# The first expert selection moved into the stepped front of a decoder kernel, and the sample's probabilities into other buffers

### What is the reference?

```python
def peer(h, w_q, subkeys, u_tab, v_tab):
    ...
        q = (xb @ w_q).reshape(blk, PEER_HEADS, 2, PEER_DHALF)
        s = jnp.einsum('thpd,hpkd->thpk', q, subkeys, preferred_element_type=jnp.float32)
        s1, i1 = lax.top_k(s[:, :, 0], PEER_TOPK)
        s2, i2 = lax.top_k(s[:, :, 1], PEER_TOPK)
        cand = (s1[..., :, None] + s2[..., None, :]).reshape(blk, PEER_HEADS, PEER_TOPK * PEER_TOPK)
        cidx = (i1[..., :, None] * PEER_NKEYS + i2[..., None, :]).reshape(blk, PEER_HEADS, PEER_TOPK * PEER_TOPK)
        top_s, sel = lax.top_k(cand, PEER_TOPK)
        idx = jnp.take_along_axis(cidx, sel, axis=-1)
        g = jax.nn.softmax(top_s, axis=-1)
        a = jnp.einsum('td,thkd->thk', xb, u_tab[idx], preferred_element_type=jnp.float32)
        wgt = (g * jax.nn.gelu(a, approximate=False)).astype(xb.dtype)
        return jnp.einsum('thk,thkd->td', wgt, v_tab[idx])
...
        def attend_sample(q, k, v, lam):
            DB = q.shape[0]
            pk = cache_k[l][page_table].reshape(DB, past_len, ATT_HEADS, 2, ATT_DH)
            pv = cache_v[l][page_table].reshape(DB, past_len, ATT_HEADS, ATT_VD)
            ...
            return diff_attend(q, k_all, v_all, pos_s, k_pos_s, lam)
```

### What does the change do?

The first selection becomes 14 steps at the end of the front's list, six of its small steps in each. The 44 steps of the sample attention are spread over 88 steps instead of 74. So that the selection and the sample attention can be alive together, the sample's probabilities leave the buffers `scores` and `scores_rest` for `w_columns` and for one buffer that joins `x2_then_y`, `y_gated` and `gate2`. The zeroing of `w_columns` moves behind the sample attention, the constants of the selection are loaded with the others, and the load of the first scores no longer waits for the sample attention's end.

```diff
+SEL_STEPS = 14
...
-    FRONT = spread(every("att", 0) + every("mix", 0), every("satt", 0))
+    FRONT = spread(every("att", 0) + every("mix", 0) + every("sel", 0), every("satt", 0))
...
-        prob_sample = [sb(n, [P, HP * NKEYS + NDEC]) for n in ("scores", "scores_rest")]
-        sc, rest = [n[:, 0:HP * NKEYS].rearrange("p (n c) -> p n c", c=NKEYS) for n in prob_sample]
-        q = prob_sample[0][:, 0:HP * NKEYS]
+        sc, rest = [sb(n, [P, HP, NKEYS]) for n in ("scores", "scores_rest")]
+        q = sc[:].rearrange("p n c -> p (n c)")
...
-        xy, yg = sb("x2_then_y", [P, D]), sb("y_gated", [P, D])
-        g2 = sb("gate2", [P, D])
+        xyg = sb("x2_then_y_and_gate2", [P, 3, D])
+        xy, yg, g2 = [xyg[:, n, :] for n in range(3)]
...
+        prob_sample = [wcol[:, 0:PAST + NDEC], xyg[:].rearrange("p n d -> p (n d)")[:, 0:PAST + NDEC]]
         sprob, vnew = prob_sample, hrow[0:NDEC, 0, :]
...
                 sp.dma_start(sgn[:, 0:2], g.map_sign).then_inc(s_c, 16)
+                sp.dma_start(iota[:], g.iota16.broadcast_to([P, TOPK])).then_inc(s_c, 16)
...
-                background = {"att": att, "mix": mix}
-                for kind, p, k in FRONT:
-                    if kind != "satt":
-                        background[kind](p, k)
-                filled(sp, ("so", 4 * NSEQ - 1))
-                for b in range(2):
-                    sp.wait_ge(s_sst2[b], 16 * H * NSEQ // 2)
-
...
-                load_scores(0)
-                sp.dma_start(iota[:], g.iota16.broadcast_to([P, TOPK])).then_inc(s_in, 16)
+
+                def pick_first(p, k):
+                    if k == 0:
+                        load_scores(0)
+                background = {"att": att, "mix": mix, "sel": pick_first}
+                for kind, p, k in FRONT:
+                    if kind != "satt":
+                        background[kind](p, k)
+                filled(sp, ("so", 4 * NSEQ - 1))
+                for b in range(2):
+                    sp.wait_ge(s_sst2[b], 16 * H * NSEQ // 2)
+
                 cols = slice(5 * D, 6 * D)
-                sp.dma_start(g2[:], g.mod[0:1, cols].broadcast_to([P, D])).then_inc(s_in, 16)
+                sp.dma_start(g2, g.mod[0:1, cols].broadcast_to([P, D])).then_inc(s_in, 16)
                 load_h2(0)
                 load_h2(1)
...
                 nc.gpsimd.memset(eps[:], EPS).then_inc(s_eps, 1)
-                nc.gpsimd.memset(wcol[:], 0.0).then_inc(s_zero, 1)
...
                 for b in range(2):
                     pool.wait_ge(s_sst2[b], 16 * H * NSEQ // 2)
+                nc.gpsimd.memset(wcol[:], 0.0).then_inc(s_zero, 1)
...
-                background = {"att": att, "mix": mix, "satt": satt}
-                for kind, p, k in FRONT:
-                    background[kind](p, k)
-
                 def gate_exp(f):
                     r = rows(f)
                     act.wait_ge(s_df, f + 1)
                     nc.scalar.activation(best[0:r], best[0:r], ACT.Exp).then_inc(s_ex, 1)
+
+                def pick_first(p, k):
+                    if k == 11:
+                        gate_exp(0)
+                background = {"att": att, "mix": mix, "satt": satt, "sel": pick_first}
+                for kind, p, k in FRONT:
+                    background[kind](p, k)
...
-                background = {"att": att, "mix": mix, "satt": satt}
-                for kind, p, k in FRONT:
-                    for quarter in range(TICK):
-                        background[kind](p, k, quarter)
-                dve.wait_ge(s_in, 32)
-
...
+                def pick_first(p, k, quarter):
+                    for i in range(6 * k + 3 * quarter // 2, 6 * k + 3 * (quarter + 1) // 2):
+                        select(0, i)
+                background = {"att": att, "mix": mix, "satt": satt, "sel": pick_first}
+                for kind, p, k in FRONT:
+                    for quarter in range(TICK):
+                        background[kind](p, k, quarter)
+                dve.wait_ge(s_in, 16)
+
...
-                for i in range(STEPS):
-                    select(0, i)
                 turned_experts(0)
```

More of the change, by code:

```diff
@@ L507 @@
 SATT_STEPS = 4 * NSEQ + 12
+SEL_STEPS = 14
 def every(kind, p):
-    n = {"att": lambda: att_steps(p), "mix": lambda: MIX_STEPS, "satt": lambda: SATT_STEPS}[kind]()
+    n = {"att": lambda: att_steps(p), "mix": lambda: MIX_STEPS, "satt": lambda: SATT_STEPS, "sel": lambda: SEL_STEPS}[kind]()
     return [(kind, p, k) for k in range(n)]
@@ L744, in tail_phase @@
         s_vr = [g.sem(f"g_v_rows{j}") for j in range(RV)]
-        NCONST = 16 * 12
+        NCONST = 16 * 13
         def filled(eng, unit):
@@ L910, in load_scores @@
                     sp.dma_start(q[0:rows(f), :], g.sc[f * P:f * P + rows(f), :]).then_inc(s_scl, 16)
-                load_scores(0)
-                sp.dma_start(iota[:], g.iota16.broadcast_to([P, TOPK])).then_inc(s_in, 16)
+                def pick_first(p, k):
[8 more added lines that the diff above has]
+                    sp.wait_ge(s_sst2[b], 16 * H * NSEQ // 2)
                 cols = slice(5 * D, 6 * D)
-                sp.dma_start(g2[:], g.mod[0:1, cols].broadcast_to([P, D])).then_inc(s_in, 16)
+                sp.dma_start(g2, g.mod[0:1, cols].broadcast_to([P, D])).then_inc(s_in, 16)
                 load_h2(0)
                 load_h2(1)
-                sp.dma_start(xy[:], g.x2[0:P, :]).then_inc(s_x, 16)
+                sp.dma_start(xy, g.x2[0:P, :]).then_inc(s_x, 16)
                 sp.dma_start(g.o_gv, g.z[NP:NT, ZGV:ZGV + D]).then_inc(s_res, 16)
@@ L922, in store_y @@
                     if d < PT:
-                        sp.dma_start(g.y_p[d * P:(d + 1) * P, :], xy[:]).then_inc(s_st, 16)
+                        sp.dma_start(g.y_p[d * P:(d + 1) * P, :], xy).then_inc(s_st, 16)
                     else:
@@ L931, in next_x2 @@
                     if d + 1 < PT:
-                        sp.dma_start(xy[:], g.x2[(d + 1) * P:(d + 2) * P, :]).then_inc(s_x, 16)
+                        sp.dma_start(xy, g.x2[(d + 1) * P:(d + 2) * P, :]).then_inc(s_x, 16)
                     if d + 1 == PT:
@@ L1273, in _ @@
                 background = {"att": att, "mix": mix, "satt": satt}
-                for kind, p, k in FRONT:
+                for kind, p, k in [step for step in FRONT if step[0] != "sel"]:
                     background[kind](p, k)
@@ L1429, in satt @@
                         act.wait_ge(s_snb, s + 1)
-                        nc.scalar.activation(sprob[s % 2][:], sprob[s % 2][:], ACT.Exp, bias=snb[:, s % 2:s % 2 + 1], scale=SCALE,
+                        nc.scalar.activation(sprob[s % 2], sprob[s % 2], ACT.Exp, bias=snb[:, s % 2:s % 2 + 1], scale=SCALE,
                                              accum_out=sse[:, s % 2:s % 2 + 1]).then_inc(s_se, 1)
@@ L1475, in columns @@
                         nc.scalar.activation(dst, w_sT[:], ACT.Copy).then_inc(s_wc, 1)
-                gate_exp(0)
                 for t in range(TILES + 1):
@@ L1684, in satt @@
                                 taken(dve, ("ss", 4 * s + grp))
-                            nc.vector.tensor_reduce(sst[:, s % 2:s % 2 + 1], sprob[s % 2][:], AX.X, ALU.max, negate=True).then_inc(s_snm, 1)
+                            nc.vector.tensor_reduce(sst[:, s % 2:s % 2 + 1], sprob[s % 2], AX.X, ALU.max, negate=True).then_inc(s_snm, 1)
                         if quarter == 2:
@@ L1890, in result @@
                         dve.wait_ge(s_g2, 16 * NSEQ)
-                    nc.vector.tensor_tensor(yg[:], ps_y[:], g2[:], ALU.mult).then_inc(s_gy, 1)
+                    nc.vector.tensor_tensor(yg, ps_y[:], g2, ALU.mult).then_inc(s_gy, 1)
                     dve.wait_ge(s_gy, t + 1)
-                    nc.vector.tensor_tensor(xy[:], yg[:], xy[:], ALU.add).then_inc(s_y, 1)
+                    nc.vector.tensor_tensor(xy, yg, xy, ALU.add).then_inc(s_y, 1)
                 def pack_sample():
```

### Where does the old version spend its time?

The page is one execution under the profiler, slowest core; times in us unless marked ns, Lnnn a source line. Parts: engine busy times, 40 slices in busy tenths (PEclk is TensorE's granted clock), DMA queues, the critical chain, the costliest instruction groups (busy, mean ns, idle before and its releaser), DMA issues.

```text
span 4729.3 us, 47123 instructions
## 1 busy us (share of the span) xinstructions
PE 2937.0 (62%) x16545; PEld 1767.8 (37%) x16545; DVE 2537.5 (54%) x5693; ACT 582.1 (12%) x1203; POOL 2676.6 (57%) x2513
## 2 busy tenths in 40 slices
PE   3888999897883575877375644555434434533344
PEld 1666777665663562444143422323201112200000
DVE  2884060242214896897675448466467456567311
ACT  1111151232110012333000100000000000000000
POOL 2222322134321567777677668677677777777675
PEclk7899999878887787888687867777656666655666
DMA  7223221589974999999999999999999999999998
GB/s 275 93 86 140 78 100 62 194 301 356 357 282 161 365 379 411 382 374 398 412 409 419 419 419 363 409 416 416 412 380 416 403 404 403 410 401 387 349 371 300
DMA packets 468719, 1550.14 MB, mean 328 GB/s; under 512 B 51638, under 2 KB 108407, under 8 KB 453084
## 3 DMA queue, kind: packets, MB, share of 16 engines
q0 software_dynamic: 351376, 1271.99, 68.7%
q1 hardware_dynamic: 116268, 262.92, 14.7%
q10 hardware_dynamic: 864, 12.58, 0.7%
HBM read 1482.18 MB, written 65.23 MB: 327 GB/s over the span
## 4 chain that ended last, share of the span: by engine, by line
POOL 31%; DMA 20%; PE 14%; issue 11%; DVE 5%; POOLq 1%; SPq 0%; ACT 0%; DVEq 0%; ACTq 0%
POOL v_rows L980 16%; DMA v_rows<-in_peer_v,expertsT 15%; POOL u_rows L971 14%; PE ps_y L1304 6%; DMA u_rows<-in_peer_u,experts 2%; DVE u_rows L1873 2%; DMA v_rows<-in_cache_v 2%; PE ps_bank L1158 2%; PE ps_bank L1164 1%; PE ps_bank L1082 1%; PE ps_y L1263 1%; PE ps_bank L1085 1%; PE ps_y L1222 1%; PE ps_bank L1106 0%; PE ps_y L1241 0%
## 5 line engine op out<-in xcount | busy, mean ns | idle before, releaser
L1873 DVE CUSTOM_DVE_ANT_0 u_rows<-u_rows,h_rows 128x1024 f32<-128x1024 f32 x1056 | 1291.9, 1225 | 1096.9 <-DMA u_rows<-in_peer_u,experts 904.7
L1304 PE MATMUL ps_y<-v_rows,w_columns 128*32 128x512 f32 x4224 | 847.2, 944 | 1389.5 <-DMA v_rows<-in_peer_v,expertsT 1352.3
L980 POOL DMA_INDIRECT v_rows<-in_peer_v,expertsT x1056 | 1145.1, 1084 | 505.9 <-issue 293.3
L971 POOL DMA_INDIRECT u_rows<-in_peer_u,experts x1024 | 1107.8, 1082 | 453.2 <-issue 294.7
L1304 PEld LDWEIGHTS ps_y<-v_rows,w_columns 128*32 128x32 f32 x4224 | 168.0, 146 | 1929.3 <-issue 1927.6
L365 PE MATMUL ps_z<-w_in_high,hT_high 128*128 128x512 f32 (+1 forms) x1008 | 402.4, 399 | 27.1 <-ACTq L389 25.1
L365 PE MATMUL ps_z<-w_in_high,hT_low 128*128 128x512 f32 (+1 forms) x1008 | 399.7, 397 | 0.0
L365 PE MATMUL ps_z<-w_in_low,hT_high 128*128 128x512 f32 (+1 forms) x1008 | 398.4, 395 | 0.0
L340 POOL CAST w_in_high<-w_in_buf 128x4096 fp32r<-128x4096 f32 x13 | 48.0, 3691 | 488.8 <-PE ps_z L365 460.4
L1164 PE MATMUL ps_bank<-turned_a,weights 128*128 128x256 f32 (+1 forms) x1280 | 271.4, 372 | 0.9 <-ACT turned_a L1327 0.9
L1158 PE MATMUL ps_bank<-weights,turned_a 128*128 128x256 f32 (+1 forms) x1152 | 265.7, 391 | 1.8 <-ACT turned_a L1327 1.8
(11 more groups left out here) (241 smaller groups left out, 3528.6 us busy)
## 6 DMA issues: line engine op xcount, KB each, us to landing
u_rows<-in_cache_kT POOLq DMA_DIRECT2D x128, 512.0 KB, 5.8
v_rows<-in_cache_v POOLq DMA_DIRECT2D x128, 512.0 KB, 6.0
weights<-in_peer_w_q SPq DMA_DIRECT2D x40, 1024.0 KB, 7.8
w_in_buf<-in_w_in POOLq DMA_DIRECT2D x14, 2048.0 KB, 9.5
scratch_z<-z_out SPq DMA_DIRECT2D x112, 256.0 KB, 2.0
weights<-in_w_att_out SPq DMA_DIRECT2D x20, 1024.0 KB, 18.2
weights<-in_w_gm_out SPq DMA_DIRECT2D x20, 1024.0 KB, 8.1
weights<-in_w_out SPq DMA_DIRECT2D x20, 1024.0 KB, 8.3
```

The lines of the kernel that those rows point to most:

```text
L971: pool.indirect_dma_start(ur[:, n % RU, :], None, g.peer_u, bass.IndirectOffsetOnAxis(ap=col, axis=0)).then_inc(s_ur[n % RU], 16)
L980: pool.indirect_dma_start(vr[:, n % RV, :], None, g.peer_v, bass.IndirectOffsetOnAxis(ap=idxT[:, t % 3, k:k + 1], axis=0)).then_inc(s_vr[n ...
L1304: last = nc.tensor.matmul(ps_y[32 * j:32 * (j + 1), b:b + CB], wcol[:, base:base + 32], vr[:, (V0[t] + i + j) % RV, b:b + CB], start=r == ...
L1873: nc.vector.tensor_tensor_reduce(ur[:, n % RU, :], ur[:, n % RU, :], hrow[:, t % 2, :], 1.0, 0.0, ALU.mult, ALU.add, a[:, s:s + 1]).then_i ...
```

### How long did it take before?

| what | value |
| --- | --- |
| measured time, median of 3 runs | 4732.44 us (4723.73 to 4733.92) |
| profiled execution: its own time | 4730.97 us |
| profiled execution: span | 4729.3 us |
| busy share of the span: TensorE (PE), VectorE (DVE), ScalarE (ACT), GpSimd (POOL) | 62%, 54%, 12%, 57% |
| dot products with gathered rows (L1873, 1056 times) | 1291.9 us busy |
| gathers of `v_rows` (L980) and `u_rows` (L971) on GpSimd | 1145.1 and 1107.8 us busy |
| loads of cached keys and values | 128 each, 512 KB each |
| the first instruction of the first selection; first gather (chain of waits) | 1470.19 us; 1522.60 us |
| data moved, mean | 1550.14 MB, 328 GB/s |

### Faster or slower?

New time over old: 1.0036, so close to no change.

The changed kernel takes 4751.02 us, the kernel before 4733.14 us (medians of 42 runs each): a ratio of 1.0036, 95% interval 1.0028 to 1.0044, so it is slower by some 17 to 18 us. The profiled execution of the changed kernel took 4753.94 us, its span 4752.3 us.

The account below looks back on a forecast made before the run. Until the scores are ready, loads and TensorE were taken to set the pace in turn, VectorE in the selection, DMA in the gathers. 40 + 10 - 8 + 3 = 45 us gained gave 4687 us, range 4662 to 4716.

Parts of the forecast that it names:

- The gathers behind run at the DMA limit and just start earlier: Expert row gathers after the first selection: at the DMA limit, claimed only to start earlier, with no time change of their own.
- A gain of 45 us from the front: All work up to the first gather: claimed 45 us shorter, as 40 + 10 - 8 + 3.
- About 40 of 65 us of TensorE's waits for cached values come back: Before the sample's value products in the front: fewer sample steps per main step return about 40 of 65 us of waiting.
- 10 us on the work: Front: products of the last four or so value steps move out, under the selection, a gain of 10 us.
- The 8 us taken off for sample steps that meet heavier products: Front: later sample steps now meet the heavy products of the mix, a loss estimated at 8 us.
- The first selection of experts stays near 51 us: Selection after the scores: claimed to stay near 51 us, as VectorE need only take four more banks in it.
- Scores load without the gate row beside them: Load of the scores before the selection: no gate row queued beside it, worth at most some 3 of 7 us.
- The strongest way to a slower end: Selection: VectorE, in program order, waits for late cached values; gathers start about 20 us later, 4752 us; chance of slower 0.04.

Follow-up runs that it names:

- the old order with the new buffers: Changed kernel with sample attention again spread over 74 attention and mix steps, selection behind, buffers as changed: 4760.89 us, ratio 1.0084 to the kernel before.

### Why was the prediction wrong?

The main cause of the slower time is the place of the row buffers, and the forecast had no term for it. Shrinking two score buffers moved `u_rows` and `v_rows`, into which the expert rows are gathered, 64 bytes down, off a multiple of 256 bytes. From then on about half of the 4096-byte packets that fill them take 160 to 170 ns and not 159, and the gathers, which run at the DMA limit for two thirds of the time, need 3247.5 and not 3206.7 us: 40.8 us more, of which 35.6 us are longer times of the gathers' own packets (2823.7 against 2788.1 us per DMA engine). With the two buffers alone put back, the changed kernel took 4707.47 us, 0.9986 of the kernel before, and its gathers 3203.7 us. With the two buffers moved up by 64 bytes in the kernel before (and all behind them by 128), it took 1.0096 of its time.

Point by point:

- *"The gathers behind run at the DMA limit and just start earlier."* This step failed, and it decided the sign. They did start 17.75 us earlier, but then took 40.8 us longer; at the limit (DMA share 1.01 in both kernels) a slower packet is paid in full. I read the change of the buffers as a matter of lifetimes and did not work out where the other buffers go.
- *A gain of 45 us from the front, the work up to the first gather.* This step failed too: the first gather came 17.75 us sooner. Over all profiles it came at 1512.72 to 1529.02 us in the four of the old order and at 1502.68 to 1507.18 us in the three of the new one, 14.6 us sooner in the mean, a third of the forecast. With the rows put back the kernel is 0.14% faster, about 7 us, and the interval reaches 0.04% slower: some 4726 us on the scale of the 4733 us before, so the forecast of 4662 to 4716 us would have missed without the slower gathers as well. Against the old order with the new buffers (1.0084) the changed kernel (1.0057, or 1.0036 over 42 runs) gains 0.3 to 0.5%, some 13 to 23 us, but the intervals of 1.0084 and 1.0057 overlap (1.0058 to 1.0111, 1.0037 to 1.0078). So the order probably helps, by less than half of the forecast; in the time of the whole kernel that is not shown.
- *About 40 of 65 us of TensorE's waits for cached values come back.* Wrong: 62.5 us remained before the scores (59.0 and 63.0 us in the other two profiles of the new order, 65.0 to 71.1 us in the four of the old one). The scores came 30.1 us sooner mainly because work left the front: TensorE was busy 463.8 and not 495.5 us until then, at a granted clock of 0.86 and not 0.83. Two profiles of the old order had a clock of 0.86 too and show 484.1 and 481.6 us, so some 20 us are moved work and the rest is probably the clock. I had put 10 us on the work and nearly all on the waits. Spreading the loads over more steps did not thin them: TensorE still had to wait for nearly the same loads. The 8 us taken off for sample steps that meet heavier products can't be told apart in these profiles.
- *The first selection of experts stays near 51 us, and VectorE need only take four more banks of value products.* Wrong: from first to last instruction it took 62.4 us, after starting 12.8 and not 11.0 us behind the last score product, the one that completes the scores. So 30.1 us became 30.1 - 1.8 - 11.2 = 17.1 us. I priced the remaining value steps by their product, 2.6 us. But a value step is a round trip of issue, landing (about 5 us) and product, and near the end of the loads the rounds came 10 to 13 us apart, while the DMA share in 1420 to 1480 us was only 0.54. Of the 11.2 us, VectorE waited 7.6 us for value products inside the selection, in three pieces of 3.8, 3.3 and 0.6 us. Taking the value banks, five and not four, cost 2.1 us, and a conversion that ran beside GpSimd's zeroing of `w_columns`, which the change put there, took 1.88 and not 0.29 us.
- *Scores load without the gate row beside them, worth some 3 us.* Right by itself: in the old order with the new buffers the selection began 7.9 us behind the last score product, and 11.0, 10.5 and 10.4 us in the three profiles where the gate row is loaded with the scores. In the changed kernel value loads run beside the load of the scores, and it began 12.8 us behind; that they are the reason is likely but not shown.
- *The strongest way to a slower end: VectorE held up inside the selection, the gathers 20 us later, 4752 us.* The hold-up happened and cost 7.6 us of the gain; the first gather was still earlier than before, so it isn't why the kernel is slower. That 4752 us stands next to the measured 4751.02 us is chance.

The Trainium skill, "DMA: Bandwidth & Descriptors", section "How a descriptor splits into AXI transactions", says that a descriptor is cut into transactions of 256 bytes, and that one which does not start on a multiple of 256 begins with the block below it. That is the boundary found here: 64, 128 and 192 bytes past it are slow, 0 is fast. By the Trainium skill's rule 4096 bytes would touch 17 blocks instead of 16, with every block counted alike an estimate of 159 x 17 / 16 = 169 ns. The trace agrees only in part: 15,002 packets of the changed kernel take just 169 ns, but nearly half stay at 159, and the mean of the packets up to 200 ns rises from 159.3 to 161.9 ns, by 1.6%. The Trainium skill speaks there of reads; the side that moved here is the one written. So its rule as the reason is an argument; what the runs show is the boundary.

What stays open is why only half of the packets slow down, and whether `u_rows` or `v_rows` weighs more; neither buffer was moved alone. `u_rows` alone does show the effect: in the first 255 us of the gathers, before any gather into `v_rows`, 94% of the 4096-byte packets took 159 ns in the kernel before, 53% in the changed one and 95% with the rows put back.

### What carries over to other kernels?

A change to one buffer's size moves every buffer allocated behind it, so compare the start addresses of the buffers that the heavy transfers fill, before and after, and keep them on multiples of 256 bytes; putting them back with 64 bytes of padding was worth 0.5 to 0.7% here. Both kernels with the quicker gathers had the rows at the same place, bytes 54016 and 86784, so another multiple of 256 was not tried. When a stage that should only start earlier also gets longer, look at the packets and the rate in it before looking for collisions: a DMA share of 1.01 at 390 and not 399 GB/s was the sign here that the transfers themselves had got slower. And price a step that waits for its own loads by the round trip, not by its product.

### What did the runs show of the hardware?

- Of the 4096-byte packets of GpSimd's queue, which load from HBM, 95% took 159 ns with the row buffers at 54016 and 86784, multiples of 256 bytes; with them 64, 128 or 192 bytes past a multiple, 46 to 54% did, with most others at 160 to 170 ns.
- At the DMA limit this is 36 to 47 us on a stretch of about 3205 us (3242.4 to 3250.3 against 3203.7 and 3206.7), or 1.1 to 1.5%.
- A median gather into `v_rows` landed 8.9 us after its issue and not 8.0 us (8.5 to 8.9 us in the five runs off the boundary), though a packet was slower by 1.6% only. That the rest is the wait for the packets ahead is likely, and not shown.
- A conversion on VectorE of 128 x 256 values took 1.88 us in all three profiles where a zeroing on GpSimd (1.90 us) ran beside it, and 0.29 us in the profiles of the kernel before and of the old order with the new buffers, where none did.
